# Clearing a stage's semaphores on five engines in place of one

**Profile.** The page is one execution under the profiler, slowest core; times in us unless marked ns, Lnnn a source line. Parts: engine busy times, 40 slices in busy tenths (PEclk is TensorE's granted clock), DMA queues, the critical chain, the costliest instruction groups (busy, mean ns, idle before and its releaser), DMA issues. The chain is left out here.

```text
span 2645.6 us, 44711 instructions
## 1 busy us (share of the span) xinstructions
PE 2379.7 (90%) x17882; PEld 2079.5 (79%) x17882; DVE 1171.3 (44%) x2127; ACT 796.6 (30%) x1513; POOL 235.9 (9%) x294
## 2 busy tenths in 40 slices
PE   7995886999968769999969999897999998999998
PEld 3553666999954458888848888686999998999998
DVE  2542862555534456777723111134121212555554
ACT  2221142444423334445421011112111112444443
POOL 0000321111011241110000000131000000000000
PEclk9997876999969967899989999898999998999999
DMA  4105301333243520000021101131211112112122
GB/s 157 67 0 163 64 1 68 130 131 135 67 173 151 235 93 1 1 1 1 1 64 25 48 24 48 67 93 60 75 47 41 46 42 89 40 48 75 48 74 75
DMA packets 133725, 183.24 MB, mean 69 GB/s; under 512 B 21952, under 2 KB 111744, under 8 KB 125088
## 3 DMA queue, kind: packets, MB, share of 16 engines
q1 hardware_dynamic: 117776, 91.91, 12.1%
q0 software_dynamic: 13664, 85.46, 8.5%
q10 hardware_dynamic: 2160, 4.14, 0.4%
HBM read 162.46 MB, written 23.16 MB: 70 GB/s over the span
## 5 line engine op out<-in xcount | busy, mean ns | idle before, releaser
L2956 DVE TENSOR_TENSOR f_a_lo<-aT,f_a_hi 128x1088 fp32r<-128x1088 f32 x128 | 164.0, 1290 | 99.0 <-ACT f_a_hi L2918 97.8
L1287 PE MATMUL c_h_ps<-c_xT_hi,c_w_hi 64*128 64x256 f32 (+1 forms) x1152 | 199.6, 312 | 0.9 <-ACT c_xb L1414 0.6
L1287 PE MATMUL c_h_ps<-c_xT_hi,c_w_lo 64*128 64x256 f32 (+1 forms) x1152 | 188.2, 292 | 0.0
L1287 PE MATMUL c_h_ps<-c_xT_lo,c_w_hi 64*128 64x256 f32 (+1 forms) x1152 | 188.1, 292 | 0.0
L2889 PE MATMUL f_ps<-f_a_hi,f_w_hi 128*128 128x384 f32 (+1 forms) x768 | 172.0, 332 | 10.8 <-DVE f_a_lo L2956 10.8
L2733 PE MATMUL e_ps<-e_h_hi,e_w_hi 128*128 128x384 f32 (+1 forms) x768 | 169.9, 329 | 11.6 <-DVE e_h_lo L2780 11.6
L2918 ACT ACTIVATE f_a_hi<-aT 128x1088 fp32r<-128x1088 f32 x128 | 141.8, 1112 | 118.6 <-PE f_ps L2889 118.2
L2889 PE MATMUL f_ps<-f_a_lo,f_w_hi 128*128 128x384 f32 (+1 forms) x768 | 170.2, 329 | 0.0
L2889 PE MATMUL f_ps<-f_a_hi,f_w_lo 128*128 128x384 f32 (+1 forms) x768 | 170.2, 329 | 0.0
L2733 PE MATMUL e_ps<-e_h_lo,e_w_hi 128*128 128x384 f32 (+1 forms) x768 | 169.7, 329 | 0.0
L2770 DVE TENSOR_TENSOR e_w_lo<-aT,e_w_hi 128x1024 fp32r<-128x1024 f32 x32 | 39.2, 1225 | 294.8 <-ACT e_w_hi L2743 294.8
(11 more groups left out here) (476 smaller groups left out, 4965.6 us busy)
## 6 DMA issues: line engine op xcount, KB each, us to landing
aT<-in_w_ffn SPq DMA_DIRECT2D x32, 512.0 KB, 4.0
f_w<-in_w_ffn SPq DMA_DIRECT2D x32, 512.0 KB, 3.5
m_w_g<-in_w_in SPq DMA_DIRECT2D x16, 512.0 KB, 5.2
w_qkv<-in_w_in SPq DMA_DIRECT2D x8, 652.0 KB, 9.0
scratch_x<-o_x POOLq DMA_DIRECT2D x9, 512.0 KB, 4.9
hT<-scratch_x POOLq DMA_DIRECT2D x4, 1152.0 KB, 6.9
scratch_hT_kept<-hT SPq DMA_DIRECT2D x1, 4352.0 KB, 19.3
hT<-scratch_hT_kept SPq DMA_DIRECT2D x1, 4352.0 KB, 14.1
```

The lines of the kernel that those rows point to most:

```text
L1287: ins = pe.matmul(h_ps[:, h, 0:n], w1_parts[wp][rows, v, 2 * c + l + CS * half, :], xT[c % RING][xp][rows, l * n + half:l * n + half + n], ...
L2956: dve.tensor_tensor(a_lo[n % AB][:], aT[:, KC * c + k, :], a_hi[n % AB][:].bitcast(F32), ALU.subtract).then_inc(a_split, 1)
```

**Starting point.**

| | before |
|---|---|
| median of three runs | 2649.48 us |
| the profiled execution's own time | 2647.24 us |
| its span in the profile | 2645.6 us |
| granted TensorE clock, mean | 0.922 of full speed |
| PE (TensorE matmul) busy | 2379.7 us, 90% of the span |
| DVE (VectorE) busy | 1171.3 us, 44% |
| ACT (ScalarE) busy | 796.6 us, 30% |
| POOL (GpSimd) busy | 235.9 us, 9% |

**Task.**

```python
def _layer(x, pos, p, past):
    u, q, kc, vc, ks, vs, kw, vw, g_nsa, g_mix = _project(x, pos, p)       # RMSNorm, one projection, rotary
    s5_y, s5_re, s5_im = _s5(u, ...)                                       # diagonal state space scan
    o_win = _win_prompt(q, kw, vw)                                         # or _win_sample with a cache
    o_cmp, p_grp = _cmp_attention(q, kc_all, vc_all, pos, p)
    o_slc = _slc_attention(q, ks_all, vs_all, pos, p_grp)
    g = jax.nn.sigmoid(g_nsa.reshape(B, T, NSA_HEADS, 3))
    o = g[..., 0:1] * o_cmp + g[..., 1:2] * o_slc + g[..., 2:3] * o_win
    nsa_out = o.reshape(B, T, NSA_WIDTH) @ p['nsa_w_up']
    yg = jax.nn.gelu(s5_y)
    s5_out = (yg * jax.nn.sigmoid(yg @ p['s5_w_glu'])) @ p['s5_w_up']
    gate = jax.nn.sigmoid(g_mix)
    merged = gate[..., :D_MODEL] * s5_out + gate[..., D_MODEL:] * nsa_out
    x = x + merged @ p['w_out']
    h = _rmsnorm(x, p['norm_ffn_w'])
    x = x + jnp.square(jax.nn.relu(h @ p['w_ffn1'])) @ p['w_ffn2']
```

**Patch.**

`Semaphores.__exit__` deals the held semaphores out in turn, and each of the five engines clears its share. The block and its barrier stay.

```diff
     def __exit__(self, *failure):
         if failure[0] is None:
             with self.nc.Block() as block:
+                share = lambda n: self.held[n::5]
+
                 @block.sync
                 def _(sp):
-                    for s in self.held:
+                    for s in share(0):
                         sp.sem_clear(s)
+
+                @block.scalar
+                def _(act):
+                    for s in share(1):
+                        act.sem_clear(s)
+
+                @block.vector
+                def _(dve):
+                    for s in share(2):
+                        dve.sem_clear(s)
+
+                @block.gpsimd
+                def _(pool):
+                    for s in share(3):
+                        pool.sem_clear(s)
+
+                @block.tensor
+                def _(pe):
+                    for s in share(4):
+                        pe.sem_clear(s)
         self.stack.close()
```

**After the run.** The edit hardly moved the run time (-0.37%).

| | before | changed |
|---|---|---|
| median, each kernel run 16 times in turn with the other | 2647.35 us | 2637.49 us |
| lowest and highest | 2634.04 and 2654.74 us | 2622.43 and 2646.79 us |
| the profiled execution's own time | 2647.24 us | 2646.79 us |
| its span in the profile | 2645.6 us | 2645.0 us |
| PE, DVE, ACT, POOL busy | 2379.7, 1171.3, 796.6, 235.9 us | 2378.1, 1172.4, 796.3, 235.9 us |

The ratio is 0.9963 with a 95% interval from 0.9945 to 0.9981: the kernel is faster by 0.37%, 9.9 us by the medians, and the interval reaches from 5.0 to 14.6 us.

A forecast was written before the change was run, and what follows sets the result against it. The prediction took SyncE's clears between stage barriers as the bound, about 17 us; shares leave 3.7 us, saving 13.3, less 1 us allowed: 2649.5 - 12.3 = 2637.2 us, range 2632.5 to 2643.5 us.

The forecast's parts named there:

- What bounds the kernel there: Between stages: all engines wait at a barrier for SyncE's clears, 0.062 us per semaphore, about 17 us for 273.
- All of it on the path: At the ten barriers between stages: no work crosses them and the last closes the kernel, so all 17 us count.
- The share of five engines: Clears after each stage: longest shares total 59 clears, 3.7 us at SyncE's price, so 13.3 us go.
- 1 us more for a slower engine and for drains that come together: At the barriers after the clears: a tenth of a microsecond a stage, 1 us, taken off the saving.
- mild rival: Clears between stages: five engines' clears pass one after another, nothing saved, 2649 us; within 0.2% had chance 0.10.
- the harsh one: Clears on TensorE: at 0.4 us each, 59 cost 23.6 us instead of 17, kernel 2656 us; slower had chance 0.03.
- Where the price was read: Engines' clears: other engines' prices look like SyncE's, VectorE 54 ns and GpSimd 44 ns a clear; TensorE and ScalarE unknown.

The follow-up runs named there:

- run 16: No follow-up run: the kernel before and the changed kernel were each timed 16 times in turn, medians 2647.35 and 2637.49 us.

**Why the prediction was right.**

It held in the direction and in the mechanism; one term of its sum was too small. The time came out nearer (2637.2 us forecast, 2637.49 us measured) than the sum deserved.

- **What bounds the kernel there.** The forecast said that after each stage four engines wait at a barrier for SyncE's run of clears, that the wait grows by 0.062 us for each semaphore, and that 273 of them cost 17 us. The trace of the kernel before has SyncE's clears themselves: 67 of them from 408.5 to 412.5 us, 0.062 us each on average. In that average is one gap of 0.41 us; the median step is 0.055 us.
- **All of it on the path.** That was right, and it is the main cause of the measured outcome. From the end of a stage's work to the end of the clears the kernel before took 19.4 us in its ten stages and the changed one 9.7 us; these 9.7 us lie well within what the times show (9.9 us, interval 5.0 to 14.6). When SyncE was made to clear everything again, with the four others still clearing their shares, these stretches were back at 19.4 us and the kernel at 1.0018 of the time before (0.9995 to 1.0041). When SyncE cleared everything five times, they grew by 62.5 us and the kernel by 74 us (60.6 to 86.8). The mean granted clock of TensorE varied as well, with a median of 0.929 in the changed kernel and 0.9255 in 26 executions of the kernel before; how much of the 9.9 us is its doing, the times do not tell.
- **The share of five engines: the term that was mis-sized.** The forecast priced the longest share at SyncE's 0.062 us a clear, 59 clears, 3.7 us, and allowed 1 us more for a slower engine and for drains that come together. The longest share was not what came last. TensorE has the fewest clears, 52, but takes 0.117 us for one, twice SyncE's price, and is the last engine at the barrier: after the S5 stage it came to its drain at 406.5 us and SyncE at 405.7. Its 52 clears take 6.1 us where 3.7 stood. Besides, a stage's fixed part rose from (19.4 - 273 x 0.062) / 10 = 0.25 us to (9.7 - 6.1) / 10 = 0.36 us: after the S5 stage TensorE starts its first clear 0.16 us behind the release, where SyncE needs 0.08. The two cost 2.4 + 1.1 = 3.5 us against the 1 us that was allowed, so the clears gave 12.3 - 2.5 = 9.8 us where the sum said 12.3; read from the ten stretches it is 9.7. The times of the kernels could not have told these two sums apart, as both lie between 5.0 and 14.6 us; the rows of the clears do.
- **The time: a hit by luck.** The forecast started from 2649.5 us, the median of three executions; the median of 16 was 2647.35, 2.1 us lower. Its saving of 12.3 us was 2.4 us more than the 9.9 that were measured. The two errors nearly cancel. Nor do single executions lie within 3 us, as it took from those three: the 16 of the kernel before reach from 2634.04 to 2654.74 us.
- **Slow by itself or by company.** With TensorE alone clearing all semaphores of the kernel before, it still took 0.118 us for one, at a granted clock of 0.50 and of 1.00 alike, its fixed part was (35.9 - 273 x 0.117) / 10 = 0.40 us a stage, and the kernel took 2668.89 us. So its price is its own. SyncE's price was likewise the same alone (0.055 us in the median) and among five (0.056 us). Clears of five engines do not pass one after another, which was the forecast's mild rival; the harsh one asked for 0.4 us a clear on TensorE, and it takes 0.117.
- **Where the price was read.** The forecast took the 54 ns of VectorE's and the 44 ns of GpSimd's clears as their price. Those are durations. From start to start VectorE takes 0.083 us and GpSimd 0.071, and SyncE's rows show the gap best: 25 ns of duration in a step of 55. The Trainium skill, Perfetto Trace Analysis, section Sequencer-only Instruction (DRAIN, etc), says why to expect it: of an instruction that the sequencer handles alone, the profile reports the execution only, and not the fetch and decode ahead of it. The traces here agree, 25 ns against 55.

**What to carry to other kernels.**

A run of semaphore clears between two barriers cost its full length here; price it from start to start, engine by engine, and not by the durations shown. Work dealt out to several engines ends with the slowest of them, so equal shares are right only for equal prices: here TensorE with 13 clears came 0.8 us behind SyncE with 14. And before a run of instructions is dealt out, see whether one instruction does it: one engine clearing by ranges needed 3.8 us in the ten stages, where five engines clearing one by one needed 9.7.

**What the runs showed of the hardware.**

- A semaphore clear takes 0.055 us on SyncE, 0.066 on ScalarE, 0.071 on GpSimd, 0.083 on VectorE and 0.117 on TensorE, start to start, in the median. The Trainium skill, Advanced Engine Details and Errata, section Clock Domains, has the sequencers of SyncE, ScalarE, GpSimd and TensorE at 1.2 GHz and VectorE's at 0.96 GHz. The four that share a clock there differ by up to a factor of two here, so the clock alone does not explain the prices; what does was not tried. TensorE's 0.117 us stood at a granted clock of 1.00 as at 0.50.
- SyncE's long runs of clears hold single gaps of 0.37 to 0.49 us: four in the 273 clears of the kernel before, 1.5 us of its 19.4 beyond the usual step, and eleven in the 1365 clears when it cleared five times. Within a stage of the latter they come 128 clears apart. What fills them was not tried.
- One clear of a range costs little more than one of a single semaphore: 35 ns of duration for 6 semaphores and 143 ns for 67 where a single one shows 25, and 0.3 us from GpSimd's drain to SyncE's after the stage with 67 semaphores.
- The same work differs by more than the effect of this change. The time outside the clear spans was 2626.2 us in the profiled execution before (2645.6 - 19.4), 2635.3 in the changed kernel's (2645.0 - 9.7) and 2620.1 in that of the kernel in which SyncE clears by ranges (2623.9 - 3.8), with the granted clock of TensorE at 0.922, 0.926 and 0.930 over the whole span. In single stages the length went with the clock: the prompt stage took 372.5 us at 0.86 and 364.5 us at 0.89.
